# Dilated attention: the copies of the turned probabilities moved ahead of a later unit's scores in the instruction streams of ScalarE and VectorE

### What does this kernel compute?

```python
def dilated_mixer(h, w_in):
    for g, (window, dil) in enumerate(DIL_GROUPS):       # (128,1), (512,4), (2048,16)
        qkv = (h @ w_in[:, base:base + 3 * MIXER_WIDTH]).reshape(B, T, 3, DIL_HEADS, DIL_HEAD_DIM)
        q = partial_rope(qkv[:, :, 0], pos)
        k = partial_rope(qkv[:, :, 1], pos)
        o, lse = dilated_group(q, k, qkv[:, :, 2], window, dil)   # masked softmax(q k^T) v
        ...
    wts = jax.nn.softmax(jnp.stack(lses, axis=0), axis=0)
    o = jnp.einsum('gbth,gbthd->bthd', wts, jnp.stack(outs, axis=0))
# the second block's modulation, computed beside it:
    mod_l = (silu_c @ w_ada[l] + b_ada[l])[:, None, :]
    mod_c = (silu_cc @ w_ada[l] + b_ada[l])[None, None, :]
```

### Which lines change?

ScalarE and VectorE walk a second list, `taken`, in which `turn` of unit x+1 stands just ahead of `score` of unit x+3, wherever it stood behind it. TensorE and the DMA queue keep `order`.

```diff
+                taken = list(order)
+                for i, f in enumerate(taken):
+                    if f[0] == "turn" and ("score", f[1] + 2) in taken[:i]:
+                        at_ = taken.index(("score", f[1] + 2))
+                        taken.insert(at_, taken.pop(i))
+
...
                 def scalar():
                     S.wait_ge(*c_in.at("c"))
                     S.activation(cv[:], cv[:], ACT.Silu).then_inc(*c_silu.up("c"))
-                    for f in order:
+                    for f in taken:
...
-                    for what, a in order:
+                    for what, a in taken:
                         if what == "rope":
```

### What does the profiler show before the change?

One profiled execution on the slowest core, in us unless ns is written; L12 is line 12 of the kernel. 1 busy time (PEld: TensorE's weight loads), 2 busy tenths in 40 slices (PEclk: granted clock), 3 DMA queues, 4 the chain that ended last, 5 costly groups with the idle time before them and its releaser, 6 DMA issues. The chain is left out here.

```text
span 3851.8 us, 35194 instructions
## 1 busy us (share of the span) xinstructions
PE 3533.9 (92%) x14276; PEld 1993.8 (52%) x14276; DVE 937.6 (24%) x1828; ACT 845.2 (22%) x1596; POOL 101.9 (3%) x108
## 2 busy tenths in 40 slices
PE   7998998998999998797999999768999889999995
PEld 5654655656545455444444444356666444444442
DVE  3311222112131444432100001053444221000012
ACT  3222111112242344421011110052333201100102
POOL 0000000000000000000000000000000001000000
PEclk9999999999999999997999999959999889999997
DMA  6131344445501000046999998512110579999993
GB/s 202 60 99 32 78 140 139 121 136 173 183 0 31 14 17 6 17 162 226 333 368 340 332 341 333 176 61 58 41 34 1 190 270 333 344 334 336 339 332 132
DMA packets 276774, 661.04 MB, mean 172 GB/s; under 512 B 34078, under 2 KB 187806, under 8 KB 260158
## 3 DMA queue, kind: packets, MB, share of 16 engines
q1 hardware_dynamic: 263870, 614.63, 46.2%
q0 software_dynamic: 12736, 44.06, 3.0%
HBM read 609.00 MB, written 46.91 MB: 170 GB/s over the span
## 5 line engine op out<-in xcount | busy, mean ns | idle before, releaser
L205 PE MATMUL PS<-W,hT 128*128 128x512 f32 x2048 | 903.1, 594 | 5.5 <-DVE hT L2714 4.1
L205 PEld LDWEIGHTS PS<-W,hT 128*128 128x128 f32 x2048 | 385.2, 191 | 466.7 <-issue 460.1
L205 PE MATMUL PS<-W,e_aT 128*128 128x512 f32 x1024 | 450.3, 592 | 1.5 <-ACT e_aT L2705 1.5
L205 PE MATMUL PS<-hT,WB 128*128 128x512 f32 (+2 forms) x864 | 365.8, 582 | 17.6 <-DMA sinT<-in_c_dil_sin 6.0
L2725 DVE TENSOR_TENSOR hT<-hT,PS 128x512 f32<-128x512 f32 x64 | 44.0, 688 | 1078.7 <-PE PS L205 1078.7
L205 PEld LDWEIGHTS PS<-W,e_aT 128*128 128x128 f32 x1024 | 189.9, 190 | 217.2 <-issue 215.2
L205 PEld LDWEIGHTS PS<-hT,WB 128*128 128x128 f32 (+1 forms) x864 | 163.9, 193 | 214.5 <-issue 182.4
L205 PE MATMUL PS<-W,OT 128*128 128x512 f32 x320 | 143.3, 608 | 18.0 <-DMA W<-in_na_w_out 9.1
L2615 POOL DMA_INDIRECT hT<-h_dram,idx x64 | 60.6, 946 | 3509.7 <-DVE idx L2483 2327.8
L205 PE MATMUL PS<-hT,ws 128*128 128x384 f32 (+1 forms) x384 | 141.8, 527 | 8.4 <-DMA ws<-in_na_w_in 8.4
L205 PEld LDWEIGHTS PS<-WB,hT 128*128 128x128 f32 x1248 | 140.7, 192 | 7.8 <-issue 7.2
(11 more groups left out here) (430 smaller groups left out, 3943.9 us busy)
## 6 DMA issues: line engine op xcount, KB each, us to landing
W<-in_moe_w_gate SPq DMA_DIRECT2D x64, 2048.0 KB, 9.1
W<-in_moe_w_up SPq DMA_DIRECT2D x64, 2048.0 KB, 8.6
W<-in_moe_w_down SPq DMA_DIRECT2D x64, 2048.0 KB, 8.9
y_dram<-hT SPq DMA_DIRECT2D x64, 512.0 KB, 9.4
WB<-in_w_in_b SPq DMA_DIRECT2D x56, 512.0 KB, 6.0
OT<-in_w_ada SPq DMA_DIRECT2D x24, 1024.0 KB, 5.3
hT<-in_w_ada SPq DMA_DIRECT2D x24, 1024.0 KB, 8.2
ws<-in_na_w_in SPq DMA_DIRECT2D x24, 512.0 KB, 5.4
```

What stands on the lines that cost most here:

```text
L205: ins = T.matmul(out_ap, a, b, start=j == 0, stop=j == n - 1)
```

### How long did it take before?

| | |
|---|---|
| time, median of 3 (lowest to highest) | 3851.98 us (3849.8 to 3853.44) |
| the profiled execution: time, span | 3853.62 us, 3851.8 us |
| PE busy, whole span | 3533.9 us, 92% |
| window 430 to 985 us (the dilated attention): PE, DVE, ACT busy | 500.42, 120.44, 98.80 of 555 us |
| the same window: mean granted TensorE clock, DMA share | 0.95, 0.46 |

### Did it help?

The kernel now needs 1.0% more time.

The changed kernel takes 3891.15 us (median of 4, 3886.03 to 3893.53) against 3851.21 us for the kernel before (median of 4): 39.9 us slower, ratio 1.0101 with a 95% interval of 1.0084 to 1.0119. The prediction had the direction and a forecast of 3873 us, and the time lies above its range. The profiled execution has a span of 3891.5 us and a mean granted clock of 0.947 (3851.8 us and 0.950 before).

A forecast was written before the change was run, and what follows sets the result against it. TensorE was taken to bound the dilated attention, about 430 to 975 us, every stall moving the end. Terms of -13, +11, +16, +1.4 and about +2.8 us gave +18, the clock +3: 3873 us, range 3860 to 3886.

The forecast's parts named there:

- The third group's wait: Stages where VectorE's rope blocks the next scores: stall goes, sum starts 3.3 us earlier, four times, -13 us.
- The eight-block stages: Turns of eight blocks: VectorE's copy ahead of the mask delays it, sum loses about 2.2 us, five times, +11 us.
- The six-block stages: Turns of six blocks: mask later, the already waiting sum loses all 3.2 us, five times, +16 us.
- Stages with three-block turns: Stages turning three blocks have no VectorE copy, so the change costs 0 there.
- The last head: Last head of the attention, without projections: adds +1.4 and about +2.8 us.
- The clock: Matmuls behind five new 2.2 us stalls: lower clock brings up to 1.7 us each, a third taken, +3 us.
- The strongest way to the other side: Mask chain hidden, sum's wait not growing, all 28 us of four long stalls won: 3824 us; faster by over 0.2%: 0.09.

The follow-up runs named there:

- The first filling: Changed kernel with 4 or 11 unneeded 512-column matmuls put into the sum's bank ahead of TensorE's wait for the ada copy: 3909.06 us, ratio 1.0145.

### Why was the prediction right in direction and too low in size?

A stage is named here by how many key blocks TensorE turns in it (three, six, eight or ten); `ada` is the part of the modulation computed in it, and the sum adds up that part's result once ScalarE has copied it. Stages are numbered from 0 to 23; those up to 17 have projections behind the sum.

The cause of the outcome: VectorE's copy of the turned group, placed ahead of the mask, makes VectorE wait for TensorE's turning before it masks the next scores. Through the row maximum, the exponential and ScalarE's ada copy, which follow in line, this makes TensorE wait at the modulation's sum: 2.1 us in the eight-block stages, where it had not waited, and 5.1 us instead of 2.1 to 2.6 us in the six-block ones. In all, the sum's waits grew from 13.7 us in 8 stages to 66.2 us in 22, while the waits that the change removes shrank by 28.7 us (30.1 to 1.4). Of the 66.2 us, 19.9 us stand in the four ten-block stages with projections, where the mask is late behind VectorE's rope in any case (17.3 us there with the list changed for ScalarE alone). On top of the waits comes slow work: behind the sums of stages 0 to 17 the changed kernel took 21.9 us longer, and TensorE's granted clock in the first 4.9 us there was 0.50 behind the 5.1 us waits of the six-block stages, 0.69 behind the 5.0 us waits of the ten-block ones and 0.65 behind the waits of 2.1 us. With the list changed for ScalarE alone the kernel took 3837.52 us, 13 us under the one before; changed for VectorE alone, 3906.11 us, 56 us over it; the full change, 40 us over it.

Point by point:

- The third group's wait goes, but the sum stands waiting soon after, 3.3 us won in each of four stages, -13 us. Right: the four stages got 3.3 to 3.8 us shorter up to the sum, 14.4 us in all.
- The eight-block stages lose about 2.2 us each, five times, +11 us. Right: 2.2 us each, 10.9 us in all.
- The six-block stages lose all 3.2 us, five times, +16 us. Right in kind: 3.0 us in three of them and 14.3 us in all, as the other two had waited 2.4 and 2.6 us before.
- Stages with three-block turns lose nothing. Right, within 0.02 us each.
- The last head adds 1.4 and 2.8 us. Right in sum: up to the sum 0.9 and 5.1 us were added, 4.5 us came back in the next two stages, where TensorE waited less for the ada loads, and with what lies behind its sums and the last stage the head added 3.7 us.
- The clock: five new 2.2 us waits bring up to 1.7 us each, a third of it taken, +3 us. This is the step that failed. Each of the five new 2.1 us waits cost the full 1.6 us, 7.9 us in all; and the waits of 5 us, in the six-block and ten-block stages, were given no clock term at all, though behind them it took 9.1 and 4.9 us longer. Behind the sums stood 21.9 us where 3 us were forecast. The other terms together came to 14.5 us against 18 us, so with the measured 22 us for the clock the forecast would have been 3892 us. Six-block stages ran 25.7 us from the sum to the next ada behind their 5.1 us waits; before they ran 22.97 us at full speed in two cases and 24.5 to 24.7 us in three.
- The strongest way to the other side: the mask's chain is hidden and all 28 us are won, 3824 us. It was not hidden in this kernel. Once the sum was put behind 7 us of projections it was, in the stages that have projections, and the kernel took 3804.08 us; without the moved copies that same late sum gave 3836.24 us.

That the clock term is a matter of TensorE standing idle, and not of buffers or loads behind the sum, is shown by filling the waits with 4.3 and 1.7 us of unneeded matmuls: the sum started within 0.1 us of where it had in stages 0 to 18, the work behind it ran at full speed, and the kernel fell from 3891.15 to 3856.74 us. The gain is larger than the 21.9 us, as the kernel before paid some of it too, 5.7 us behind its sums; the remaining 7 us come from sums that start slightly earlier and from the last head.

Nor are the 21.9 us all new loss. The kernel before had slow work ahead of the sum as well: behind its 7.1 us waits the values took 3.1 to 3.6 us where 1.95 us is the full-speed time (the granted clock was 0.50 from 733.32 to 739.20 us). That slow work went with those waits: of the 14.4 us won up to the sum, 7.8 us are less waiting, and the other 6.6 us are put down to it. So an estimate from these numbers is that the slow clock cost the changed kernel about 15 us more than the one before (21.9 less 6.6), and the longer waits the rest of the 36.8 us by which it was behind soon after the attention.

The Trainium skill, page "TensorE: Matmul & The Clock Gate", section "HAM oscillation — how this bites in real kernels", tells of a kernel whose engine goes back to the lower clock in each wait between short bursts, so that every burst starts slow and pays again. The changed kernel's trace agrees: a granted clock of 0.50 in the 4.9 us behind the 5.13 us wait, in each of the five six-block stages with projections.

### What carries over to other kernels?

When one engine's queue is reordered, follow the chain of what that engine now does later to the next wait of the busiest engine: a copy that is ready sooner is worth nothing if the engine must stand still for its input ahead of work that others need. Move the copy only on the engine that loses little by it, here ScalarE, and leave the other: with ScalarE alone moved, its exponential started 3.5 us behind the start of `ada` in a six-block stage, as before, and in an eight-block one 3.0 us behind it instead of 1.6, where the sum had slack for all but 0.14 us of it. Look also at the next small operation that needs the same chain: moving the sum alone behind 7 us of projections won 19 us, ScalarE's moved copies alone 13 us, and the sum together with both engines' copies 46 us. ScalarE's copies with the late sum and without VectorE's were not run, so whether VectorE's move is worth anything once the sum is late stays open. Price every new wait of TensorE with the slow stretch behind it, which for waits of 2 to 5 us was here mostly another 1.4 to 3.1 us, and in some cases nothing.

### What did the runs show of the hardware?

A wait of the same length did not always lower the clock. In the kernel before, 2.13 us waits at the sum were followed by 22.97 us to the next ada in stages 0 and 4, and by 24.67 us in stage 12. With VectorE alone changed, the 2.1 us waits of stages 1 and 5 cost nothing behind them (23.36 us) and those of stages 9 and 13 cost 1.6 us; the 5.13 us waits of its six-block stages were followed by 24.4 to 25.4 us, against 25.7 us in the changed kernel. Windows of the kernel before, in the same columns as above, show how the wait of 2.13 us in stage 12 is followed by a partly slow stretch, while behind the same wait in stage 0 the granted clock was 1.00. What sets one case apart from the other was not found.

```profile
773.35:775.48 2.13, 0.00 (x1) 0.03 (x2) 0.42 (x3) 2.07 (x4) 0.00 (x0) 1.00 0.97 318
775.48:781.00 5.52, 5.52 (x9) 2.11 (x10) 0.00 (x0) 1.18 (x3) 0.00 (x0) 0.69 0.74 245
```

A matmul of 128x128 weights with 512 columns in float32 appears as two records, about 0.43 us each from start to start, so it costs 0.86 us at full speed: 5 of them took 4.46 us with 10 records. The first filling came out twice too long because 0.43 us was read as the whole.
